# FP32 matmuls in three passes: the activation tiles lie at a growing distance from the weights, in steps of 16 and of 4 bytes

### What is the reference?

```python
# block 1
h = rms_norm(x, attn_norm_w);  proj = h @ w_in                     # 2048 -> 6448
y = concat([rwkv7_mixer(proj[:3360]), gdn_mixer(proj[3360:])])
x = x + y @ w_out
h = rms_norm(x, ffn_norm_w)
x = x + (silu(h @ w_gate) * (h @ w_up)) @ w_down                   # 2048 -> 5632 -> 2048
x = rms_norm(x, final_norm_w)
# block 2
a = rms_norm_2(x, mix_norm)
x = x + fox_mixer(a)                                               # 2048 -> 3*2048+16, attention, 2048 -> 2048
x = x + (silu(gate) * val) @ w_down_2                              # gate, val = conv3(h @ w_up_2)
```

### What was edited?

The tiles of `H` get a pitch of `TP` = 260 elements (1040 bytes), those of `HID` a pitch of `TF` = 257 elements (1028 bytes). The second part of either begins a multiple of 256 bytes behind the first. The base of `H` moves down by 768 bytes, which leaves it at a multiple of 256. All instructions that write or read the tiles take the first 256 elements of each pitch; their number and their sizes stay. Bytes from the start of the weights to that of tile k were -64 modulo 256 for every k; they become 16k - 64 for `H` and 4k - 64 for `HID`, modulo 256 (`HID` itself begins at a multiple of 256 plus what the larger `H` moves it by, 33280 bytes, again a multiple of 256).

```diff
+TF = 257
-        o += 1024
+        o += 256
         h0 = o
-        H = at("H", [P, 2, KT, T], h0, F32R); o += 32768
+        H = at("H", [P, 2, KT, TP], h0, F32R); o += 2 * KT * TP * 4
         r2 = o
-        COLS = at("COLS", [P, NT, P], h0 + 24576)
+        COLS = at("COLS", [P, NT, P], h0 + 25600)
-        HID = at("HID", [P, 2, FT, T], r2, F32R)
-        f0 = r2 + 2 * FT * T * 4
+        HID = at("HID", [P, 2, 11328], r2, F32R)[:, :, 0:FT * TF].rearrange("p a (k t) -> p a k t", t=TF)
+        f0 = r2 + 2 * 11328 * 4
...
-                    A(H[:, 0, 2 * e:2 * e + 2, :], NSQ[:, 2 * e:2 * e + 2, :], ACT.Copy).then_inc(S("h_hi"), 1)
+                    A(H[:, 0, 2 * e:2 * e + 2, 0:T], NSQ[:, 2 * e:2 * e + 2, :], ACT.Copy).then_inc(S("h_hi"), 1)
...
-                    A(HID[:, 0, bass.ds(g * 4, 4), :], HS[:], ACT.Copy).then_inc(S("hid_hi"), 1)
+                    A(HID[:, 0, bass.ds(g * 4, 4), 0:T], HS[:], ACT.Copy).then_inc(S("hid_hi"), 1)
...
             def h_in(part, k):
-                return H[:, part, k, :]
+                return H[:, part, k, 0:T]
...
-                             hcol=lambda part, k: HID[:, part, k, :], h_wait=(S("hid_made"), made0 + 10))
+                             hcol=lambda part, k: HID[:, part, k, 0:T], h_wait=(S("hid_made"), made0 + 10))
```

More of the change, by code:

```diff
@@ L138, in build @@
         chunk_go = at("chunk_go", [P, T], masks + 4096)
-        assert masks + 5120 <= end and r2 + 90112 + 16600 <= end, (r2, masks, end)
+        assert masks + 5120 <= end, (r2, masks, end)
         XIN = at("XIN", [P, NT, D], r2)
@@ L693, in _ @@
             got("ya_full")
-            A(H[:, 0, 0:PAIRS, :], BH[:], ACT.Copy).then_inc(S("mix_hi"), 1)
+            A(H[:, 0, 0:PAIRS, 0:T], BH[:], ACT.Copy).then_inc(S("mix_hi"), 1)
             got("cols_made")
@@ L735, in _ @@
             got("yb_full")
-            A(H[:, 0, PAIRS:KT, :], OG[:], ACT.Copy).then_inc(S("mix_hi"), 1)
+            A(H[:, 0, PAIRS:KT, 0:T], OG[:], ACT.Copy).then_inc(S("mix_hi"), 1)
             def ffn_phase(u0, evac, tail):
@@ L836, in _ @@
                     got("att_summed")
-                    A(H[:, 0, h - 2, :], ps[4 + z][:, 0:T], ACT.Copy).then_inc(S("att_hi"), 1)
+                    A(H[:, 0, h - 2, 0:T], ps[4 + z][:, 0:T], ACT.Copy).then_inc(S("att_hi"), 1)
             out_phase(U_OUT2, N_OUT2, 4)
@@ L855, in tail_ffn2 @@
                     act.wait_ge(S("hid_full"), g + 1)
-                    A(HID[:, 0, bass.ds(g * 4, 4), :], YV[:], ACT.Copy).then_inc(S("hid_hi"), 1)
+                    A(HID[:, 0, bass.ds(g * 4, 4), 0:T], YV[:], ACT.Copy).then_inc(S("hid_hi"), 1)
             ffn_phase(U_FFN2, evac_ffn2, tail_ffn2)
@@ L920, in norm @@
                         s = slice(2 * e - 2, 2 * e)
-                        V.tensor_tensor(H[:, 1, s, :], NSQ[:, s, :], H[:, 0, s, :].bitcast(F32), ALU.subtract)\
+                        V.tensor_tensor(H[:, 1, s, 0:T], NSQ[:, s, :], H[:, 0, s, 0:T].bitcast(F32), ALU.subtract)\
                             .then_inc(S("h_made"), 1)
@@ L1238, in _ @@
             got("mix_hi")
-            V.tensor_tensor(H[:, 1, 0:PAIRS, :], BH[:], H[:, 0, 0:PAIRS, :].bitcast(F32), ALU.subtract)\
+            V.tensor_tensor(H[:, 1, 0:PAIRS, 0:T], BH[:], H[:, 0, 0:PAIRS, 0:T].bitcast(F32), ALU.subtract)\
                 .then_inc(S("mix_made"), 1)
@@ L1327, in _ @@
             got("mix_hi")
-            V.tensor_tensor(H[:, 1, PAIRS:KT, :], OG[:], H[:, 0, PAIRS:KT, :].bitcast(F32), ALU.subtract)\
+            V.tensor_tensor(H[:, 1, PAIRS:KT, 0:T], OG[:], H[:, 0, PAIRS:KT, 0:T].bitcast(F32), ALU.subtract)\
                 .then_inc(S("mix_made"), 1)
@@ L1392, in tail_ffn1 @@
                     dve.wait_ge(S("hid_hi"), g + 1)
-                    V.tensor_tensor(HID[:, 1, bass.ds(g * 4, 4), :], HS[:],
-                                    HID[:, 0, bass.ds(g * 4, 4), :].bitcast(F32), ALU.subtract)\
+                    V.tensor_tensor(HID[:, 1, bass.ds(g * 4, 4), 0:T], HS[:],
+                                    HID[:, 0, bass.ds(g * 4, 4), 0:T].bitcast(F32), ALU.subtract)\
                         .then_inc(S("hid_made"), 1)
@@ L1503, in out_lo @@
                 got("att_hi")
-                V.tensor_tensor(H[:, 1, h, :], ps[4 + h % 2][:, 0:T], H[:, 0, h, :].bitcast(F32), ALU.subtract)\
+                V.tensor_tensor(H[:, 1, h, 0:T], ps[4 + h % 2][:, 0:T], H[:, 0, h, 0:T].bitcast(F32), ALU.subtract)\
                     .then_inc(S("att_made"), 1)
@@ L1546, in tail_ffn2 @@
                     dve.wait_ge(S("hid_hi"), g + 12)
-                    V.tensor_tensor(HID[:, 1, bass.ds(g * 4, 4), :], YV[:],
-                                    HID[:, 0, bass.ds(g * 4, 4), :].bitcast(F32), ALU.subtract)\
+                    V.tensor_tensor(HID[:, 1, bass.ds(g * 4, 4), 0:T], YV[:],
+                                    HID[:, 0, bass.ds(g * 4, 4), 0:T].bitcast(F32), ALU.subtract)\
                         .then_inc(S("hid_made"), 1)
@@ L1610, in down @@
                             unit(b + 2 + j, [4 + 2 * j, 5 + 2 * j], GROUP, plain, g=i, step=4,
-                                 hcol=lambda part, k: HID[:, part, bass.ds(i * 8 + k, 1), :])
+                                 hcol=lambda part, k: HID[:, part, bass.ds(i * 8 + k, 1), 0:T])
                     for j in range(18, 22):
                         unit(b + j, [2 * j, 2 * j + 1], GROUP, plain, last=j == 21,
-                             hcol=lambda part, k: HID[:, part, k, :], h_wait=(S("hid_made"), made0 + 11))
+                             hcol=lambda part, k: HID[:, part, k, 0:T], h_wait=(S("hid_made"), made0 + 11))
             def norm(k, presummed=True):
```

### Where does the old version spend its time?

How to read it: one execution, slowest core, us unless ns; L and a number is a source line. 1 busy time by engine, 2 the same in 40 slices (tenths; PEclk the granted TensorE clock), 3 DMA queues, 4 the chain that set the end, 5 groups by cost and what they waited for, 6 DMA issues and landing times.

```text
span 2762.2 us, 57089 instructions
## 1 busy us (share of the span) xinstructions
PE 2625.6 (95%) x24185; PEld 2545.2 (92%) x24185; DVE 1494.2 (54%) x1679; ACT 1109.7 (40%) x1050; POOL 69.2 (3%) x69
## 2 busy tenths in 40 slices
PE   7999988889899999999999799998999999999999
PEld 6999878478889999999999799986989999999999
DVE  5457567374554454444444544546456676676444
ACT  3333413231335444444333433434345555454333
POOL 1000040000100000000010000000100000000000
PEclk8999989679999999999999899997999999999999
DMA  5555200000545565555555356530545555566664
GB/s 164 188 190 186 91 2 4 1 1 27 170 153 188 194 197 189 192 197 190 193 193 178 102 196 196 188 118 1 172 160 188 196 196 187 193 197 189 193 197 153
DMA packets 169214, 421.74 MB, mean 153 GB/s; under 512 B 17462, under 2 KB 22139, under 8 KB 168859
## 3 DMA queue, kind: packets, MB, share of 16 engines
q1 hardware_dynamic: 168699, 419.13, 46.7%
q10 hardware_dynamic: 416, 1.18, 0.1%
HBM read 418.16 MB, written 2.10 MB: 152 GB/s over the span
## 4 chain that ended last, share of the span: by engine, by line
PE 88%; DVE 8%; ACT 2%; issue 1%; SPq 0%; DMA 0%; DVEq 0%; POOL 0%; ACTq 0%; POOLq 0%
PE ps L1581 25%; PE ps L1582 25%; PE ps L1583 25%; DVE LOW L879 1%; PE ps L1621 1%; PE ps L2001 1%; DVE NSQ L913 1%; ACT HIW L508 1%; PE ps L1671 1%; PE ps L1678 1%; PE ps L1705 1%; PE ps L1715 1%; PE ps L1734 1%; PE ps L1712 1%; PE ps L1969 1%
## 5 line engine op out<-in xcount | busy, mean ns | idle before, releaser
L879 DVE TENSOR_TENSOR LOW<-RAW,HIW 128x2048 fp32r<-128x2048 f32 (+2 forms) x400 | 910.4, 2276 | 1020.7 <-ACT HIW L508 1020.7
L1581 PE MATMUL ps<-H,HIW 128*128 128x256 f32 x4928 | 1373.7, 279 | 43.0 <-DVE LOW L879 21.2
L1582 PE MATMUL ps<-H,HIW 128*128 128x256 f32 x4928 | 1371.3, 278 | 0.0
L1583 PE MATMUL ps<-H,LOW 128*128 128x256 f32 x4928 | 1371.2, 278 | 0.0
L508 ACT ACTIVATE HIW<-RAW 128x2048 fp32r<-128x2048 f32 (+2 forms) x400 | 760.8, 1903 | 1202.1 <-PE ps L1583 1202.1
L1581 PEld LDWEIGHTS ps<-H,HIW 128*128 128x128 f32 x4928 | 936.0, 190 | 47.1 <-issue 26.1
L1582 PEld LDWEIGHTS ps<-H,HIW 128*128 128x128 f32 x4928 | 932.7, 189 | 0.0
L1583 PEld LDWEIGHTS ps<-H,LOW 128*128 128x128 f32 x4928 | 932.2, 189 | 0.0
L1581 PE MATMUL ps<-HID,HIW 128*128 (+1 forms) x1408 | 388.7, 276 | 1.3 <-DVE LOW L879 1.3
L1582 PE MATMUL ps<-HID,HIW 128*128 (+1 forms) x1408 | 388.6, 276 | 0.0
L1583 PE MATMUL ps<-HID,LOW 128*128 (+1 forms) x1408 | 388.6, 276 | 0.0
(11 more groups left out here) (351 smaller groups left out, 1787.7 us busy)
## 6 DMA issues: line engine op xcount, KB each, us to landing
RAW<-in_ffn_w_up SPq DMA_DIRECT2D x264, 512.0 KB, 4.5
RAW<-in_ffn_w_down SPq DMA_DIRECT2D x176, 512.0 KB, 4.6
RAW<-in_w_in SPq DMA_DIRECT2D x96, 512.0 KB, 4.2
RAW<-in_fox_w_in SPq DMA_DIRECT2D x96, 512.0 KB, 4.3
RAW<-in_ffn_w_gate SPq DMA_DIRECT2D x88, 512.0 KB, 3.8
RAW<-in_w_out SPq DMA_DIRECT2D x32, 512.0 KB, 4.9
RAW<-in_fox_w_out SPq DMA_DIRECT2D x32, 512.0 KB, 4.9
RAW<-in_w_in SPq DMA_DIRECT2D x4, 576.0 KB, 4.9
```

Source lines behind the costliest of these rows:

```text
L879: V.tensor_tensor(LOW[:, u_const % 4, 0:n], RAW[:, u_const % 4, 0:n], HIW[:, u_const % 2, 0:n].bitcast(F32), ALU.subtract).then_inc(lo_mad ...
L1581: mm(o_, hi_w, h_hi, start=start, stop=False)
L1582: mm(o_, hi_w, h_lo, start=False, stop=False)
L1583: i = mm(o_, lo_w, h_hi, start=False, stop=stop)
```

### What were the times without the change?

| what | before |
|---|---|
| time, median of 2 runs | 2784.89 us (2782.08 to 2787.71) |
| the profiled execution: own time, span | 2763.92 us, 2762.2 us |
| TensorE matmul, share of the span | 95% |
| VectorE, ScalarE | 54%, 40% |
| mean granted TensorE clock | 0.959 |
| chain of work that ended last: TensorE, VectorE, ScalarE | 88%, 8%, 2% |
| DMA, mean over the span | 153 GB/s |

### Faster or slower?

New time over old: 1.018, so slower.

The changed kernel takes 2834.96 us (2834.06 and 2835.86), the kernel before 2784.89 us (2782.08 and 2787.71): ratio 1.018, 95% interval 1.0133 to 1.0226, 50 us slower. That it is slower is clear of the interval; whether by more than 2% is not. The profiled execution took 2834.06 us with a span of 2832.3 us, 70.1 us over the span of before. Against 13 later executions of the kernel before, run beside the last three experiments (2752.49 to 2801.9 us, median 2778.82), the difference is 56 us. The wide spread of an unchanged kernel turns out to have, for the most part, the same cause as the slowdown.

The account below looks back on a forecast made before the run. The prediction took TensorE to bound the kernel and added a guessed mean loss of 0.5 ns on each of 19,008 matmuls, 10 us, to 2785 us, giving 2795 us, 8 times in 10 between 2740 and 2870 us.

Parts of the forecast that it names:

- TensorE bounds the kernel: Matmuls on H and HID: 19,008 matmuls during which TensorE is never idle, at granted clock 1.00 (2.4 GHz).
- The change acts on the few ns that a matmul takes over 256 columns' time, and each ns is worth 19 us: Matmuls on H and HID: some 6.5 ns beyond 106.7 ns (10.8 in first projection); one ns on each is 19 us, 0.7%.
- The first projection shows that one distance can have two paces: First and later projections differ by 4.4 ns at the same distance, so distance alone does not set the pace.
- The tiles take the mean over all distances, and that mean is 0.5 ns slower, 10 us in all: All 19,008 matmuls on H and HID: going round gives the mean pace, assumed about 0.5 ns slower, 10 us.
- The rival, that going round brings the first projection's 4.4 ns to the other 16,704 matmuls: Projections after the first: 4.4 ns more per matmul, 73 us longer, 2858 us; slower by over 2% had chance 0.28.
- The rival on the other side: All projections: the round avoids two thirds of a 133 us conflict, 89 us saved, 2696 us; over 2% faster had chance 0.13.

Follow-up runs that it names:

- the last three experiments: Against the kernel before: all tiles at distance 112, 2748.23 us; all at 96, 2870.9 us. Against the changed kernel: HID back at 1024 bytes, H at 1040, 2816.69 us.

### Why was the prediction right in direction and too small in size?

The main cause of the measured outcome: the pace of back-to-back matmuls depends on the distance between the activations they stream and the weights that TensorE loads meanwhile, modulo 256 bytes. Before, every activation tile lay at one distance, 192, which often has the quickest pace seen; now the tiles lie at many distances, and most are slower. In the matmuls run by themselves, without any other work, the distance 192 gave 113.3 or 117.8 ns and the sixteen distances in steps of 16 an average of 117.9 ns; in the changed kernel the matmuls on H (steps of 16 bytes) took 118.0 ns and those on HID (steps of 4) 118.8 ns each. Weights and activations moved together by 64 bytes gave the same paces again, so it is the distance and not the activations' own address. With all tiles at one constant distance of 112 bytes the kernel took 2748.2 us, and with all at 96 bytes 2870.9 us.

- **TensorE bounds the kernel: right.** It is busy throughout the stretches read in the middle of the projections, at a granted clock of 1.00 (2.4 GHz). "Never idle" was a little too strong: it waited 44 us in all before the matmuls on H and HID, and 42 us after the change. Busy time of VectorE and ScalarE hardly moved (1494.2 to 1496.3 us, 1109.7 to 1109.7 us) and the waits did not grow, so the other engines did not cause the loss.
- **The change acts on the few ns that a matmul takes over 256 columns' time, and each ns is worth 19 us: right.** Between the two traces the projections grew by 76.5 us, 4.1 ns for each of their 18,816 matmuls with the waits counted in, and the span by 70.1 us. The rest is no part of the prediction: the stretch of attention took 102.3 us at a mean granted clock of 0.78 before and 96.1 us at 0.84 after. The kernel with all tiles at the distance 96 took 102.3 us for it as well, at 0.77, so it does not go with the distance.
- **The first projection shows that one distance can have two paces: right, and more than was made of it.** The kernel before at its distance of 192 bytes falls into 113.3 or 117.8 ns after a wait and stays there until another. In a second trace of the unchanged kernel the first projection ran at 113.3 ns and the gate and up projection of block 1 at 117.8. Fifteen further executions of the unchanged kernel took 2751 to 2802 us.
- **The tiles take the mean over all distances, and that mean is 0.5 ns slower, 10 us in all: the first half right, the size of the term wrong.** The mean over the distances did come out, tile by tile: the paces of the 16 tiles of H run from 113.3 to 120.0 ns and are those of their distances in the matmuls run alone, within 0.5 ns. But 0.5 ns was a guess, as no row of before held a second distance. Between the two profiled executions it measured 4.3 ns a matmul (113.9 to 118.2 ns over the eight stages). Against a kernel that stays at 113.3 ns throughout it is 4.8 ns, and 87 us (2834.96 against 2748.23 us). Between the medians it is 50 us, 2.6 ns a matmul, because the two executions of before were long themselves: they lie 34 and 39 us over the 2748.2 us of the kernel at the constant distance of 112. Most likely some of their stages held the pace of 117.8 ns, but no trace of these two was kept. The forecast of 2795 us missed by 40 us. That 2834.96 us lies in the range of 2740 to 2870 us owes more to the width of the range than to the sum: the loss was forecast at 10 us and measured 50.
- **The rival, that going round brings the first projection's 4.4 ns to the other 16,704 matmuls and costs 73 us (2858 us): near the number of the two traces, by another way.** The span grew by 70.1 us, and the first projection itself did not change (271.6 and 272.0 us). But the other stages did not take over its pace: their tiles have paces from 113.3 to 120.0 ns, and that the mean on H, 118.0 ns, falls beside the slow pace of the old distance, 117.8 ns, is a coincidence. The sum was on a profiled execution's rows but was added to a median that held 21 us more than that execution (2784.89 against 2763.92 us), so its time came out 23 us too high. The prediction had the row of the first projection before it and gave it less weight than it deserved: two paces on identical addresses could be read as a sign that 113.3 ns was the good end of something, with more room above it than below.
- **The rival on the other side, that the time over 256 columns is a conflict at the old distance which others avoid, 2696 us: did not come.** With the matmuls run alone, none of 64 distances in steps of 4 bytes and 64 in steps of 16 gave less than 113.3 ns.

How the profile and the Trainium skill read together. The Trainium skill, on the page SBUF — State Buffer, section "Who interferes with whom", lists two read ports for TensorE, one for the moving operand and one for the weight load, as independent, and states that TensorE never waits on anyone. Here the pace is not free of how the two operands lie: 16 bytes more or less between them are 120.0 or 113.3 ns a matmul (distances 96 and 112). The measurement decides. The Trainium skill, on the page TensorE: Matmul & The Clock Gate, section "Back-to-back issue gap", says that in a stream of pairs matmul and weight load set the spacing together. That fits a pace that goes by the place of both operands, though no run here stopped the weight loads. Its 262 cycles for the gap of a single matmul of 256 columns would be, as an estimate, 109.2 ns at 2.4 GHz; no steady pace of the pairs here came below 113.3 ns.

What stays open: that the loss arises where the two reads meet in the memory is inferred from its dependence on their distance alone; no counter of the chip shows the meeting, and no run stopped the weight loads. Why one distance can hold two or three paces, and why a wait ends in one or the other, is open too.

### What carries over to other kernels?

Where float32 matmuls with a weight load each run back to back, count the matmuls in a stretch without waits, work out ns per matmul, and compare stages of like shape: a few per cent between them, at the same granted clock, can come from operand addresses. Then fix one offset between moving operand and weights for all tiles (modulo 256 bytes) by a short map of the matmuls alone, each distance entered from idle and from either side, and take one that is quick from every start; here 112 bytes saved 20 to 30 us (2748.23 us against 2768.13 or, with the two longest executions of the kernel before, 2778.82 us) and cut the spread from 49 to 5 us. A tile pitch that goes round buys the mean of all distances, which is worse than the best one held.

### What did the runs show of the hardware that was not expected?

- The pace of these matmuls repeats every 256 bytes of distance, to 0.1 ns, and runs from 113.3 to 123.4 ns when the distance goes in steps of 4 bytes.
- It has memory: at 192 bytes 113.3 or 117.8 ns, at 16 bytes 113.3, 116.6 or 118.7 ns, by what ran before. A wait of 0.81 us changed it in the middle of a stage, and 24 short matmuls of different lengths ahead of the same work split 14 to 10.
- Fifteen executions of the unchanged kernel spread over 50 us (2751.47 to 2801.9 us) at mean granted clocks of 0.959 to 0.963; at the distance of 112 bytes ten executions lay within 5 us. So the two paces make most of the spread. A smaller part is the clock in the stretch of attention: 102.3 us at 0.78 in one trace of the unchanged kernel, 97.9 us at 0.81 in the other.
